# Transposes of a state-space scan by DMA instead of TensorE, and weight casts placed in other stages

**Profile.** The page is one execution under the profiler, slowest core; times in us unless marked ns, Lnnn a source line. Parts: engine busy times, 40 slices in busy tenths (PEclk is TensorE's granted clock), DMA queues, the critical chain, the costliest instruction groups (busy, mean ns, idle before and its releaser), DMA issues.

```text
span 1654.9 us, 23294 instructions; the slowest of 8 cores (1650.1 to 1654.9 us)
## 1 busy us (share of the span) xinstructions
PE 1616.0 (98%) x9054; PEld 784.7 (47%) x9054; DVE 747.6 (45%) x1126; ACT 508.8 (31%) x741; POOL 144.7 (9%) x228
## 2 busy tenths in 40 slices
PE   5899999999999999999999999999999999999998
PEld 2444555555554444455444444444444444444444
DVE  4664699888840003566625211122222347443333
ACT  4754577777742110003312332111111000021112
POOL 1001233333320000000000000000000000000000
PEclk8999999999999999999999999999999999999999
DMA  8823255998449210024442534022221536454443
GB/s 217 226 87 52 49 112 97 140 136 153 96 90 178 39 23 6 12 36 61 69 53 39 90 52 64 1 38 39 39 40 38 165 115 212 153 167 152 153 152 119
DMA packets 60926, 155.43 MB, mean 94 GB/s; under 512 B 31425, under 2 KB 34625, under 8 KB 51649
## 3 DMA queue, kind: packets, MB, share of 16 engines
q0 software_dynamic: 13456, 58.20, 23.7%
q1 hardware_dynamic: 19618, 88.39, 16.5%
q10 hardware_dynamic: 27744, 7.34, 2.8%
HBM read 178.03 MB, written 40.89 MB: 132 GB/s over the span
## 4 chain that ended last, share of the span: by engine, by line
PE 93%; ACT 3%; DMA 2%; issue 1%; DVE 1%; POOL 0%; ACTq 0%; DVEq 0%; SPq 0%; POOLq 0%
PE ps L257 91%; DMA wu<-wu 2%; PE ps L276 2%; ACT cs L229 1%; DMA xt<-x 1%; ACT L229 1%; DVE xs L245 0%; ACT xs L231 0%; PE ps L260 0%; ACT gst L229 0%; ACT tt L229 0%; ACT jk L231 0%; POOL wu L279 0%; DVE h L245 0%; DVE amt L235 0%
## 5 line engine op out<-in xcount | busy, mean ns | idle before, releaser
L257 PE MATMUL ps<-xm,wr 128*128 128x512 bf16 x1280 | 296.0, 379 | 1.7 <-ACT gst L229 1.7
L257 PE MATMUL ps<-wb,xm 128*128 128x512 bf16 x1024 | 222.7, 379 | 0.0
L257 PE MATMUL ps<-xm,zr 128*128 128x512 bf16 x1024 | 222.3, 379 | 0.0
L257 PE MATMUL ps<-wo,m 128*128 128x512 bf16 (+1 forms) x1040 | 221.2, 376 | 0.0
L257 PEld LDWEIGHTS ps<-xm,wr 128*128 128x128 bf16 x1280 | 119.2, 98 | 127.8 <-issue 4.9
L257 PE MATMUL ps<-xm,gr 128*128 128x512 bf16 x768 | 169.7, 379 | 0.0
L257 PEld LDWEIGHTS ps<-wo,m 128*128 128x128 bf16 x1040 | 101.8, 98 | 119.5
L257 PEld LDWEIGHTS ps<-xm,zr 128*128 128x128 bf16 x1024 | 99.9, 98 | 119.2
L257 PEld LDWEIGHTS ps<-wb,xm 128*128 128x128 bf16 x1024 | 99.6, 98 | 118.9
L257 PE MATMUL ps<-wu,xm 128*128 128x512 bf16 x512 | 120.7, 394 | 13.1 <-DMA wu<-wu 7.7
L231 ACT ACTIVATE jk<-h 128x2048 bf16<-128x2048 f32 (+2 forms) x20 | 31.4, 1571 | 323.9 <-DVE h L245 323.9
(11 more groups left out here) (179 smaller groups left out, 1768.0 us busy)
## 6 DMA issues: line engine op xcount, KB each, us to landing
xt<-x SPq DMA_DIRECT2D x16, 1024.0 KB, 9.3
x<-x SPq DMA_DIRECT2D x16, 1024.0 KB, 8.3
out<-h SPq DMA_DIRECT2D x15, 1024.0 KB, 5.8
wr<-wm POOLq DMA_DIRECT2D x20, 512.0 KB, 11.8
gscr<-gst SPq DMA_DIRECT2D x20, 512.0 KB, 11.7
gr<-gscr SPq DMA_DIRECT2D x20, 512.0 KB, 4.4
wob<-wo POOLq DMA_DIRECT2D x8, 1024.0 KB, 26.3
zr<-wm POOLq DMA_DIRECT2D x16, 512.0 KB, 7.0
```

The lines of the kernel that those rows point to most:

```text
L257: return S.op("pe", lambda e: e.matmul(out_, lhsT, rhs, start=start, stop=stop), r, w, signal=signal)
```

**Old kernel.**

| | before |
|---|---|
| time, median of 3 runs | 1657.9 us (1656.29 to 1807.56) |
| time of the profiled execution | 1656.59 us |
| its span, slowest of 8 cores | 1654.9 us (1650.1 to 1654.9) |
| TensorE busy | 1616.0 us (98%) |
| VectorE busy | 747.6 us (45%) |
| ScalarE busy | 508.8 us (31%) |
| GpSimd busy | 144.7 us (9%) |
| chain of work that ended last | 93% TensorE, 3% ScalarE, 2% DMA |
| output weights cast to bf16 (`wob<-wo`) | 8 transfers, 26.3 us from issue to landing |
| the scan's matmuls from `UG` | from 166.7 to 490.7 us |

**Reference program.**

```python
xn = rmsnorm(h, norm_g)
v_c, g_c, z_c, u_s, z_s, gl_c, gl_s = split(xn @ w_in)
y_c = silu(layernorm(causal_depthwise_conv(v_c * sigmoid(g_c)))) * silu(z_c)
# state-space scan: 64 groups of 16 channels, 64 complex states each
lam_bar = exp(lam * step)
bu = einsum("gph,blgh->blgp", b_bar, u_s)           # per group
states[t] = lam_bar * states[t - 1] + bu[t]
y_s = gelu(real(einsum("ghp,blgp->blgh", c_mat, states)) + d_skip * u_s)
y_s = y_s * sigmoid(y_s @ w_glu + b_glu) * silu(z_s)
merged = sigmoid(gl_c + b) * (y_c @ w_conv) + sigmoid(gl_s + b) * (y_s @ w_ssm)
out = rmsnorm(h + merged @ w_out, final_g)
```

**Modification.** From the second quad on, `ug_dma` takes the place of `ugt`: a transpose by DMA, issued by ScalarE's queue in the second of the quad's four steps instead of the third. For this `UG` has rows of 144 in place of 129 elements, with the meta token's column at 15, and the buffers behind it are moved. `btr` becomes a transpose by DMA too, with the last block left to TensorE (`btr_pe`). The casts leave the scan: eight go into the second half of the gate projection, twelve into the first half of the value projection (with these, all casts of the two branches' weights are done), and the eight of the output weights go into the merging stage.

```diff
--- before.py
+++ after.py
@@ -612,10 +612,11 @@
...
-        UGo = (D0 + 90592, D0 + 49344)
-        UG = [T(f"ug{i}", [128, 4, 2, 129], BF16, UGo[i]) for i in range(2)]
+        UGo = (D0 + 90752, D0 + 49344)
+        UGs = [dsrc() for _ in range(2)]
+        UG = [T(f"ug{i}", [128, 4, 2, 144], BF16, UGo[i]) for i in range(2)]
         UGb = [t.buf() for t in UG]
...
...
@@ -787,6 +788,12 @@
         MAGICT, MAGICb = const2 = (T("magic", [128, 1], F32, LWOFF + 8192), None)
         MAGICb = MAGICT.buf()
         S.op("pool", lambda e: e.memset(MAGICT.ap, MAGIC), w=(MAGICb,))
+
+        def ug_meta(q):
+            s = q % 2
+            uv = UG[s].ap.rearrange("p g r c -> p (g r) c")
+            cp("dve", uv[:, :, 15:16], UGM.ap[:, 4 * q:4 * q + 4, :].rearrange("p g r -> p (g r)").unsqueeze(2),
+               r=(UGMb,), a=(UGb[s],))
 
         def ugt(q):
             s = q % 2
@@ -797,13 +804,20 @@
                    U.ap[:, 4 * q + i // 2, i % 2].rearrange("p t h -> p (t h)"), ident,
                    r=(UB[q], IDPb), w=(PB[bk],), signal=(i == 7))
             uv = UG[s].ap.rearrange("p g r c -> p (g r) c")
-            cp("dve", uv[:, :, 1:129], pT.rearrange("p (i c) -> p i c", i=8), r=(PB[bk],), a=(UGb[s],))
-            cp("dve", uv[:, :, 0:1], UGM.ap[:, 4 * q:4 * q + 4, :].rearrange("p g r -> p (g r)").unsqueeze(2),
-               r=(UGMb,), a=(UGb[s],))
+            cp("dve", uv[:, :, 16:144], pT.rearrange("p (i c) -> p i c", i=8), r=(PB[bk],), a=(UGb[s],))
+            ug_meta(q)
+
+        def ug_dma(q):
+            s = q % 2
+            S.op("act", lambda e: e.dma_start_transpose(
+                out=UG[s].ap.rearrange("p g r c -> p (g r) c")[:, :, 16:144],
+                in_=U.ap[:, 4 * q:4 * q + 4].rearrange("p g r t h -> p (g r t h)")),
+                 (UB[q],), (), (UGb[s],), src=UGs[s])
+            ug_meta(q)
 
         def vmm(g):
             s, gi, v = (g // 4) % 2, g % 4, g % 2
-            rhs = UG[s].ap[:, gi].rearrange("p r c -> p (r c)")
+            rhs = UG[s].ap[:, gi, :, 15:144]
             mm(ps2[v][:, 0:NCH], WV[s].ap[:, gi, 0:128], rhs, True, True, r=(WVb[s], UGb[s]), w=(PB[2 * v],),
                signal=False)
             mm(ps2[v][:, 512:512 + NCH], WV[s].ap[:, gi, 64:192], rhs, True, True, r=(WVb[s], UGb[s]),
@@ -829,7 +843,7 @@
             bk = misc()
             for g in range(4):
                 o_ = ps[bk][:, g * 128:(g + 1) * 128]
-                mm(o_, UG[s].ap[:, g, par, 1:129], TT[s].ap[:, g].rearrange("p t h -> p (t h)"), True, False,
+                mm(o_, UG[s].ap[:, g, par, 16:144], TT[s].ap[:, g].rearrange("p t h -> p (t h)"), True, False,
                    r=(UGb[s], TTb[s]), w=(PB[bk],))
                 mm(o_, DD[s].ap[:, g, 0, par, :], G1[s].ap[:, g].rearrange("p t h -> p (t h)"), False, False,
                    r=(DDb[s], G1b[s]), w=(PB[bk],))
@@ -840,7 +854,9 @@
                 ps[bk].rearrange("p (g t h) -> p g t h", g=4, t=8), AF.Gelu_apprx_tanh, r=(PB[bk],),
                 a=(YSTb[ys][par],))
 
-        def btr(b, par):
+        YSs = [[dsrc() for _ in range(2)] for _ in range(2)]
+
+        def btr_pe(b, par):
             ys = b % 2
             bk = misc()
             pT = ps[bk].bitcast(BF16)
@@ -849,6 +865,13 @@
                    w=(PB[bk],), signal=(t == 7))
             cp("dve" if par == 0 else "act", YS.ap[:, b, par * 1024:(par + 1) * 1024], pT, r=(PB[bk],),
                w=(YSB[b][2 * par], YSB[b][2 * par + 1]))
+
+        def btr(b, par):
+            ys = b % 2
+            S.op("act", lambda e: e.dma_start_transpose(
+                out=YS.ap[:, b, par * 1024:(par + 1) * 1024].rearrange("p (t c) -> p t c", t=8),
+                in_=YST[ys].ap[:, par].rearrange("p t c -> p (t c)")),
+                 (YSTb[ys][par],), (YSB[b][2 * par], YSB[b][2 * par + 1]), src=YSs[ys][par])
 
 
         par = params()
@@ -928,8 +951,7 @@
         def load_wb(i):
             dma("pool", WB[i].ap, wb_src[i], WBs[i % 3], w=(WBb[i],))
 
-        casts = [("w", 0, i) for i in range(10)] + [("o", n, h) for n in range(4) for h in range(2)]
-        casts += [("w", 1, i) for i in range(10)]
+        casts = [("w", p, i) for p in range(2) for i in range(10)] + [("o", n, h) for n in range(4) for h in range(2)]
 
         def cast(ev):
             if not casts:
@@ -959,12 +981,11 @@
                         tab_b(q + 1)
                         prep_wv(q + 1)
                     prep_g2(q)
+                    if nx:
+                        ug_dma(q + 1)
                 if st == 2 and nx:
-                    ugt(q + 1)
                     prep_g1(q + 1)
                     prep_g2a(q + 1)
-                if st % 2 == 0:
-                    cast((S.eng["pe"]["src"], S.eng["pe"]["src"].count))
                 if st == 3:
                     if q + 2 < 16:
                         prep_wt(q + 2)
@@ -992,9 +1013,9 @@
         pump(1)
         ymm(15, 1)
         pump(2)
-        btr(7, 0)
+        btr_pe(7, 0)
         pump(1)
-        btr(7, 1)
+        btr_pe(7, 1)
         pump(200)
 
 
@@ -1039,12 +1060,16 @@
             for j in range(NTILE):
                 bk = nb8()
                 tok_unit(WB[nb], WBb[nb], j, bk)
+                if nb == 1 and j % 2 == 1:
+                    cast((S.eng["pe"]["src"], S.eng["pe"]["src"].count))
                 act(av(nb, j), ps[bk].rearrange("p (g h) -> p g h", h=8), AF.Tanh, scale=0.5, r=(PB[bk],),
                     w=(AT[nb][j],))
             if nb == 0:
                 load_wb(3)
         def v_unit(nb, j, bk):
             tok_unit(WB[2 + nb], WBb[2 + nb], j, bk)
+            if nb == 0 and j < 12:
+                cast((S.eng["pe"]["src"], S.eng["pe"]["src"].count))
             stt(av(nb, j), av(nb, j), 1.0, ps[bk].rearrange("p (g h) -> p g h", h=8), ALU.add, ALU.mult,
                 r=(PB[bk],), w=(AT[nb][j],), a=tuple(AB[4 * nb:4 * nb + 4]))
 
@@ -1407,6 +1432,8 @@
                         r=(PB[bk], TMPb[2 * tn + which]), w=(MAb[2 * tn + which],))
                 stt(M0.ap[:, j, n * 512:(n + 1) * 512], MA[2 * tn + 1].ap, 0.5, MA[2 * tn].ap, ALU.mult, ALU.add,
                     r=(MAb[2 * tn], MAb[2 * tn + 1]), w=(M0B[j][n],))
+                if n % 2 == 1:
+                    cast((S.eng["pe"]["src"], S.eng["pe"]["src"].count))
             if j + 2 < 6:
                 w4.append([load_gw(16 + j + 2), load_gw(32 + j + 2), load_mw(wcv_d[j + 2]), load_mw(wss_d[j + 2])])
 
```

More of the change, by code:

```diff
@@ L614, in build @@
         SSb = [t.buf() for t in SS]
-        UGo = (D0 + 90592, D0 + 49344)
-        UG = [T(f"ug{i}", [128, 4, 2, 129], BF16, UGo[i]) for i in range(2)]
+        UGo = (D0 + 90752, D0 + 49344)
+        UGs = [dsrc() for _ in range(2)]
+        UG = [T(f"ug{i}", [128, 4, 2, 144], BF16, UGo[i]) for i in range(2)]
         UGb = [t.buf() for t in UG]
-        CQo = (D0 + 75840, D0 + 51424)
+        CQo = (D0 + 76032, D0 + 51648)
         WT, G1, G2, WV, TT, CM, M7 = [], [], [], [], [], [], []
@@ L629, in build @@
         WTb, G1b, G2b, WVb, TTb, CMb, M7b = [[t.buf() for t in L_] for L_ in (WT, G1, G2, WV, TT, CM, M7)]
-        CSo = (D0 + 82304, D0 + 57312)
+        CSo = (D0 + 82496, D0 + 57536)
         CS = [T(f"cs{i}", [128, 4, 2, NCH], F32, CSo[i]) for i in range(2)]
         CSb = [t.buf() for t in CS]
-        BCT = [T(f"bct{i}", [128, 4, 4, 16], F32, D0 + 92704 + 1024 * i) for i in range(4)]
+        BCT = [T(f"bct{i}", [128, 4, 4, 16], F32, D0 + 93056 + 1024 * i) for i in range(4)]
         BCTb = [t.buf() for t in BCT]
         BCTs = [dsrc() for _ in range(4)]
-        MT = [T(f"mt{i}", [128, 4, 8, 16], F32, D0 + 67648 + 2048 * i) for i in range(4)]
+        MT = [T(f"mt{i}", [128, 4, 8, 16], F32, D0 + 67840 + 2048 * i) for i in range(4)]
         MTb = [t.buf() for t in MT]
-        DM7 = [T(f"dm7{i}", [128, 4, 16], F32, D0 + 81728 + 256 * i) for i in range(2)]
+        DM7 = [T(f"dm7{i}", [128, 4, 16], F32, D0 + 81920 + 256 * i) for i in range(2)]
         DM7b = [t.buf() for t in DM7]
@@ L748, in prep_t @@
                 r=(PB[bk],), w=(TTb[s],))
-        MP = T("mp", [128, 4, 8, 16], F32, D0 + 65600)
+        MP = T("mp", [128, 4, 8, 16], F32, D0 + 65792)
         MPb = [MP.buf(0, 1024), MP.buf(1024, 2048)]
-        MQ = [T("mq0", [128, 2, 8, 16], F32, D0 + 96800), T("mq1", [128, 2, 8, 16], F32, LWOFF + 8224)]
+        MQ = [T("mq0", [128, 2, 8, 16], F32, D0 + 97152), T("mq1", [128, 2, 8, 16], F32, LWOFF + 8224)]
         MQb = [t.buf() for t in MQ]
```

**Effect.** Run time went down by 0.64%.

The kernel with the change takes 0.9936 times the time of the kernel before, with an interval of 0.9918 to 0.9953: its runs lie at 1646.5 to 1646.8 us, those of before at 1656.3 to 1657.9 us, so it is about 10.7 us faster. Some runs of either kernel had the cores of one die at a lower clock and took 4 to 16% longer; all comparisons here leave them out. The profiled execution took 1646.79 us, and its slowest core has a span of 1645.2 us, 9.7 us less than before.

A forecast was written before the change was run, and what follows sets the result against it. TensorE was taken to bound the scan; removing 232 transposes at 77 ns saves 17.8 us, 1657.9 - 17.8 = 1640.1, plus about 1 us back for late transposes, giving 1641 us, range 1632 to 1655.

The forecast's parts named there:

- TensorE sets the pace of the scan: In the scan from 200 to 400 us TensorE is busy 99.6 and 99.3 of each 100 us, so removing its instructions shortens it.
- The copies out of PSUM: In the scan, VectorE also loses most of these copies; no time was given for it.
- 77 ns for a transpose: 128 transposes of each kind take 9.8 us on TensorE, so the 232 removed from the scan save 17.8 us.
- About 1 us back for late transposes: In the scan, single transposes by DMA that land late give back about 1 us of the saving.
- ScalarE near 86 of 100: In the scan, 29 DMA issues of 1.23 us add 11 us per 100 to ScalarE, still under TensorE.
- Taking the casts out leaves room: Moving casts out of the scan frees the DMA engines, which were full from 300 to 400 us; no time was given.
- The strongest way to the other side: Scan transposes queued behind gate weights and stores land 4 us late for 15 quads: about 1700 us; slower had chance 0.05.
- The merging stage has room: The merging stage, where eight casts go, has the DMA engines at a share of 0.21, so nothing waits there.

**Why the prediction was right, and where its sum was off.**

The forecast was that TensorE sets the pace of the scan, so that 232 transposes taken from it, at 77 ns each, save 17.8 us, of which about 1 us comes back. The time lies in the predicted range and moved the way that was forecast: 1641 us with a range of 1632 to 1655, against some 1646.7 us, 0.9936 times before (0.9918 to 0.9953). The mechanism was right. The saving was 10.7 us (9.8 between the two profiled executions) and not 16.8, as two terms of the sum were off the same way, the price of a transpose by 5 us and the waits that come back by 2; that the time stayed in the range is owed to its width.

**The main cause of the gain.** TensorE sets the pace of the scan, and 232 transposes left it. Groups of eight 128-column transposes started 0.44 us before the matmul that followed them, so 29 groups are worth 29 x 0.44 = 12.8 us. Putting 640 extra transposes into the kernel before made it 34 us slower (1.0204 times, 1.0186 to 1.0223), 53 ns for each, which shows that this is their price. From the scan's 12.8 us a rise of TensorE's waits has to be taken, from 1.7 to 4.8 us; 12.8 - 3.1 = 9.7 us, and the scan became 9.4 us shorter (343.7 to 334.3 us, from its first matmul on transposed inputs to the last matmul of the gate units that fill it). The copies out of PSUM that left VectorE and ScalarE with the transposes can't be the cause: before, TensorE waited in the scan for 1.7 us in all.

**The step that failed: 77 ns for a transpose.** The sum divided the busy time of 128 transposes, 9.8 us, by their number. The last transpose of each group of eight is listed with its full 219 ns, most of which overlaps with the matmul behind it. Counted from start to start a transpose costs 55 ns, and the removed work is 12.8 us and not 17.8. The Trainium skill, Trainium Kernel Development and Optimization, Performance Expectations, says that matmul busy time is a bad metric for how close a kernel is to roofline, because matmuls are pipelined; this trace agrees as far as the price of a group goes, with 77 ns by busy time against 55 by starts. The Trainium skill, TensorE: Matmul & The Clock Gate, Back-to-back issue gap, gives about 81 ns for a sustained 128-column matmul with its weight load and about 56 for an isolated one; in this stream the measured 53 to 55 ns decide.

**About 1 us back for late transposes.** Late transposes took 1.2 us, as forecast. But TensorE also waited 3.6 us in place of 1.7 for ScalarE to evict gate units (to copy a finished one out of its PSUM bank), which the sum did not have. In every second quad (four groups of the scan) ScalarE evicts a finished gate unit only after five microseconds of work on the next quad's table of sines, and TensorE then lacks a bank. Half of the output transposes had filled that wait for nothing: with them gone it grew from 0.21 to 0.65 us. When the sines alone were moved behind a piece of gate work, TensorE's waits for the eviction disappeared and the kernel took 0.9922 times before (0.9908 to 0.9936), with a scan 5.0 us shorter than after the change and runs about 2 us shorter. With the output transposes back on TensorE the scan was only 4.0 us longer than after the change, not 14 x 0.44 = 6.2; that kernel as a whole was about 6 us slower than after the change (0.9972 times before, 0.9962 to 0.9983). These two kernels lost 1.6 and 2.1 us behind the scan, where on the slowest core TensorE's granted clock was 0.91 for 20 us around a wait for VectorE of 2.3 to 2.7 us, and matmuls took up to 634 ns in place of 379. The kernels before and after have a wait of 2.3 us there too, with such matmuls on none and on one of eight cores; why the number of cores differs is not explained.

**ScalarE near 86 of 100.** The prediction added 29 issues of 1.23 us each to ScalarE's busy time and so put it near 86 us of each 100. This load did not come. Busy time leaves issues out, so that it stayed at 75.6 and 78.2 us of each 100 proves nothing; but in the timeline ScalarE's operations run on beside the issue of a transpose (one issued from 228.44 us for 1.39 us lies across operations that start at 228.29 and 229.35 us). So 29 x 1.23 us was not to be added to ScalarE's work; what it did cost was its order, not its load.

**Taking the casts out leaves room.** The prediction said that the scan's DMA engines get room when the casts of weights to bf16 leave it. This was right, and told as a side matter, while the whole result hangs on it. With the casts back in the scan the kernel took 1.0369 times before (1.0345 to 1.0393), about 3.7% slower instead of 0.6% faster: the input transposes landed up to 33.5 us after their issue, and TensorE waited 61.2 us for them, nearly all of it in three waits of 15 to 24 us. The casts moved alone changed nothing that could be measured (0.9979, 0.9936 to 1.0022, with the scan 343.7 us long as before). So the two parts don't add up: the casts' move wins nothing without the transposes by DMA, and those lose without it. The strongest way to the other side that the prediction named, transposes that land some 4 us late in each of 15 quads, at about 1700 us, is this mechanism, with the wrong transfers: not gate weights and stores delay the transposes but the eight casts of 1 MB. With only the twenty casts of 256 KB in the scan TensorE waited 0.4 us for transposes, and the kernel took 0.9949 times before (0.9926 to 0.9971). The Trainium skill, DMA: Bandwidth & Descriptors, Issuing engines are not separate DMA queues, says that transfers of all issuing engines run on the same 16 DMA engines and interleave; the trace agrees, as casts issued by GpSimd delay transposes issued by ScalarE. Whether the size of a cast does it or how full the casts together keep the DMA engines, and why a transpose suffers more than a store beside it (24.0 us to landing for one of 256 KB against 14.6 for a 512 KB store issued 2 us earlier), was not tried.

**The merging stage has room.** Right: with the large casts there, the gate weights landed after 15.7 us in place of 7.0, and TensorE had no gap from 1000 to 1300 us.

**What to carry to other kernels.**

Price an instruction that is to leave a pipelined engine by the distance between starts in the timeline, not by its group's busy time; and look for a wait just behind it, which its removal may only lengthen. Before a transfer takes the place of an instruction on the engine that sets the pace, look at what large transfers share its stretch: the same transposes by DMA won 0.6% with eight 1 MB casts out of the way and lost 3.7% beside them. Where an engine that is not busy sets a wait, try its order first.

**What had not been expected of the hardware.**

ScalarE computes while its queue issues a transpose by DMA: in the kernel with the change the issue from 228.44 us for 1.39 us lies beside an operation from 228.29 us and another from 229.35. Beside the 1 MB casts, with the DMA engines' share at 0.99 from 280 to 300 us, the issue itself takes longer: issues of output transposes took up to 17.1 us, in place of 1.25 in the median without these casts. This is the tile `ys` of the kernel with the casts back in the scan (least, median and greatest issue in ns), and ScalarE's timeline there:

```profile
L871 ACTq DMA_TRANSPOSE ys<-yst x14: 1248/2260/17135, 229.2 to 537.6; - x14
```

```profile
286.95 1.16 ACT L229 ACTIVATE cs<-cs,hpi 128x1032 f32<-128x1032 f32 x1
287.05 10.99 ACTq L871 DMA_TRANSPOSE ys<-yst  x1
288.01 0.67 ACT L229 ACTIVATE gst<-ps,bgh 128x512 bf16<-128x512 f32 x1
306.60 0.69 ACT L229 ACTIVATE gst<-ps,bgh 128x512 bf16<-128x512 f32 x1 [17.92 <-PE ps L257]
```

One eviction still starts inside the long issue, at 288.01 us.
